# Squared key norms from the diagonal of the key products on VectorE instead of squares and products with ones

### What is the reference?

```python
def _l2norm(x):
    return x * lax.rsqrt(jnp.sum(x * x, axis=-1, keepdims=True) + EPS)

qd = _l2norm(qd.reshape(Bn, L, DN_HEADS, DN_DK)) * (DN_DK ** -0.5)
kd = _l2norm(kd.reshape(Bn, L, DN_HEADS, DN_DK))
...
kb = k * beta[..., None]
lower = jnp.where(strict, jnp.einsum('bnihd,bnjhd->bnhij', kb, k) * decay, 0.0)
tmat = jax.lax.linalg.triangular_solve(lower + eye, ...)
```

### Which lines change?

The squares of the keys and their products with ones are left out for the prompt tokens; the 8 sample tokens keep them. The squared norm of a prompt key is taken from the diagonal of the key products in PSUM: VectorE multiplies the four blocks of a half by the identity into U's place, sums each row, adds epsilon, inverts and multiplies by beta, in a new function `weigh` that stands ahead of `lower` for each half. The root on GpSimd waits for both halves.

```diff
--- before.py
+++ after.py
@@ -962,7 +962,7 @@
         qs_ps, o2_ps = (x[3][:, i, :] for i in range(2))
         ssq_ps = [bankp[1][:, 0:NT + 1], x[2][:, 0, 0:NT + 1]]
         S = semaphores(nc, m, "dn", "ba_done gates_stepped dve_step g_ready gc_done act_gates gates_ready projected "
-                       "evac_act ssq_done ssq_kept weight_ready root_ready tap0 conv_done silu_done squared "
+                       "evac_act ssq_done ssq_kept k_summed weight_ready root_ready tap0 conv_done silu_done squared "
                        "R_done decay_ready KK_done U_ready QK_done kv_turned kv_ready "
                        "aT_ready turned_T Tt_ready T_ready Us_ready M_done M_copied TMt_done blocks_ready "
                        "Uc_ready T_updated Tt_updated ks_done qs_done X_ready qs_scaled v_done vn_copied o2_done "
@@ -1074,7 +1074,7 @@
                     else:
                         pe.wait_ge(S["evac_act"], 12 * h + 5)
                     pe.wait_ge(S["squared"], 2 * h + w + 1)
-                    for t in range(NT + 1):
+                    for t in range(0 if w else NT, NT + 1):
                         n = P if t < NT else NB
                         mm = nc.tensor.matmul(ssq_ps[w][0:n, t:t + 1], sqs[:, t * P:t * P + n], m.ones[:, 0:1],
                                               start=True, stop=True)
@@ -1321,7 +1321,8 @@
                         act.wait_ge(S["ssq_done"], 2 * h + 1)
                     elif h:
                         act.wait_ge(S["TMt_done"], 12 * h)
-                    nc.scalar.activation(sqs, cm[:, h % 2, WPOS[part], :], ACT.Square).then_inc(S["squared"], 1)
+                    at = slice(0, TOK) if part == "q" else slice(SEQ, TOK)
+                    nc.scalar.activation(sqs[:, at], cm[:, h % 2, WPOS[part], at], ACT.Square).then_inc(S["squared"], 1)
 
                 def exponentiate(h, u):
 
@@ -1495,25 +1496,29 @@
                 def keep_sums(h, w):
 
                     dve.wait_ge(S["ssq_done"], 2 * h + w + 1)
-                    nc.vector.tensor_scalar(m.norm_s[:, w, h:h + 1], ssq_ps[w][0:NB, NT:NT + 1], EPS, None, ALU.add)
+                    ins = nc.vector.tensor_scalar(m.norm_s[:, w, h:h + 1], ssq_ps[w][0:NB, NT:NT + 1], EPS, None, ALU.add)
                     if w:
-                        nc.vector.tensor_scalar(nq[:, h % 2], ssq_ps[w][:, 0:NT], EPS, EPS * DK, ALU.add, ALU.mult
-                                                ).then_inc(S["ssq_kept"], 1)
-                        return
-                    if h:
-                        dve.wait_ge(S["root_ready"], h)
-                    nc.vector.tensor_scalar(nk, ssq_ps[w][:, 0:NT], EPS, None, ALU.add).then_inc(S["ssq_kept"], 1)
-                    dve.wait_ge(S["ssq_kept"], 2 * h + 1)
-                    step(nc.vector.reciprocal(inv_nk, nk))
-                    nc.vector.tensor_tensor(weight[:, h % 2], beta[:, :, h], inv_nk, ALU.mult
-                                            ).then_inc(S["weight_ready"], 1)
-                    dve.wait_ge(S["weight_ready"], h + 1)
-
-                def lower(h, u):
-
+                        ins = nc.vector.tensor_scalar(nq[:, h % 2], ssq_ps[w][:, 0:NT], EPS, EPS * DK, ALU.add, ALU.mult)
+                    ins.then_inc(S["ssq_kept"], 1)
+
+                def weigh(h, u):
+
+                    own = slice(4 * u, 4 * u + 4)
                     if h:
                         dve.wait_ge(S["M_done"], 12 * h)
+                        dve.wait_ge(S["root_ready"], h)
                     dve.wait_ge(S["KK_done"], 2 * h + u + 1)
+                    step(nc.vector.tensor_tensor(half(U_, u), x[2], bcast(m.ident.unsqueeze(1), [P, 4, P]), ALU.mult))
+                    step(nc.vector.tensor_reduce(inv_nk[:, own], half(U_, u), AX.X, ALU.add))
+                    nc.vector.tensor_scalar(nk[:, own], inv_nk[:, own], EPS, None, ALU.add).then_inc(S["k_summed"], 1)
+                    dve.wait_ge(S["k_summed"], 2 * h + u + 1)
+                    step(nc.vector.reciprocal(inv_nk[:, own], nk[:, own]))
+                    nc.vector.tensor_tensor(weight[:, h % 2, own], beta[:, own, h], inv_nk[:, own], ALU.mult
+                                            ).then_inc(S["weight_ready"], 1)
+                    dve.wait_ge(S["weight_ready"], 2 * h + u + 1)
+
+                def lower(h, u):
+
                     dve.wait_ge(S["decay_ready"], 8 * h + 4 * (u + 1))
                     for c in range(4 * u, 4 * u + 4):
                         ins = nc.vector.scalar_tensor_tensor(out=U_[:, c, :], in0=x[2][:, c - 4 * u, :],
@@ -1545,6 +1550,7 @@
                     elif slot in taps:
                         conv_taps(h, *taps[slot])
                     if slot in (14, 17):
+                        weigh(h, slot // 17)
                         lower(h, slot // 17)
                     elif slot in (15, 18):
                         first_Tt(h, slot // 18)
@@ -1680,7 +1686,7 @@
 
                 def root(h):
 
-                    pool.wait_ge(S["ssq_kept"], 2 * h + 1)
+                    pool.wait_ge(S["k_summed"], 2 * h + 2)
                     if h:
                         pool.wait_ge(S["kv_ready"], 4 * h)
                     nc.gpsimd.tensor_tensor(root_nk, nk, plus_half, ALU.pow).then_inc(S["root_ready"], 1)
```

### Where does the old version spend its time?

How to read it: one execution, slowest core, us unless ns; L and a number is a source line. 1 busy time by engine, 2 the same in 40 slices (tenths; PEclk the granted TensorE clock), 3 DMA queues, 4 the chain that set the end, 5 groups by cost and what they waited for, 6 DMA issues and landing times. The chain is left out here.

```text
span 2864.9 us, 37486 instructions
## 1 busy us (share of the span) xinstructions
PE 2698.2 (94%) x15153; PEld 1821.4 (64%) x15153; DVE 943.1 (33%) x2004; ACT 557.3 (19%) x1309; POOL 395.1 (14%) x438
## 2 busy tenths in 40 slices
PE   6999999999899999999999889999997599999993
PEld 3555677667667777777777778888754344444441
DVE  4444344334334453344445241221123311111113
ACT  2122122212132232223222231111000011111110
POOL 3111211121221221112112100000000000000002
PEclk9999999999999999999999599999999699999997
DMA  6112211312101110111011356640211599999995
GB/s 242 38 37 81 87 45 53 92 53 78 49 5 27 32 32 1 32 32 31 1 32 32 121 180 213 215 151 23 89 68 36 221 421 423 421 424 413 411 408 210
DMA packets 162502, 398.08 MB, mean 139 GB/s; under 512 B 11579, under 2 KB 102971, under 8 KB 150019
## 3 DMA queue, kind: packets, MB, share of 16 engines
q1 hardware_dynamic: 147842, 361.14, 33.9%
q0 software_dynamic: 6176, 21.83, 2.0%
q10 hardware_dynamic: 8336, 13.03, 1.2%
HBM read 323.02 MB, written 73.14 MB: 138 GB/s over the span
## 5 line engine op out<-in xcount | busy, mean ns | idle before, releaser
L483 PE MATMUL at_p<-ring,hT 128*128 128x512 f32 x1152 | 539.2, 615 | 1.1 <-PEq L2846 1.1
L1064 PE MATMUL dn_p<-hT,ring 128*128 128x344 f32 x1536 | 476.0, 454 | 0.0
L483 PEld LDWEIGHTS at_p<-ring,hT 128*128 128x128 f32 x1152 | 304.1, 274 | 167.3 <-issue 90.8
L1064 PEld LDWEIGHTS dn_p<-hT,ring 128*128 128x128 f32 x1536 | 277.7, 190 | 116.5
L2015 PE MATMUL mx_prod<-hT,ring 128*128 128x256 f32 (+1 forms) x1024 | 232.8, 381 | 3.0 <-PEq L2846 3.0
L2015 PEld LDWEIGHTS mx_prod<-hT,ring 128*128 128x128 f32 x1024 | 194.4, 190 | 31.2 <-issue 3.1
L2015 PE MATMUL mx_prod<-oBT,ring 128*128 128x256 f32 (+1 forms) x512 | 118.2, 385 | 3.7 <-DMA ring<-in_w_out_b 3.7
L1677 POOL TENSOR_SCALAR ring<-ring,conv_w 128x1024 f32<-128x1024 f32 x24 | 68.3, 2847 | 364.2 <-ACT ring L1309 364.2
L2688 PE MATMUL ex_ps_g<-ring,ex_xT 128*128 128x512 f32 x256 | 115.0, 602 | 0.0
L2715 PE MATMUL ex_y_ps<-ring,ex_hidT 128*128 128x512 f32 x256 | 114.1, 599 | 0.0
L2701 PE MATMUL ex_ps_l<-ring,ex_xT 128*64 128x512 f32 x512 | 113.4, 595 | 0.0
(11 more groups left out here) (463 smaller groups left out, 3438.4 us busy)
## 6 DMA issues: line engine op xcount, KB each, us to landing
ring<-in_w_e_gate SPq DMA_DIRECT2D x32, 2048.0 KB, 13.6
ring<-in_w_e_up SPq DMA_DIRECT2D x32, 2048.0 KB, 15.6
ring<-in_w_e_down SPq DMA_DIRECT2D x32, 2048.0 KB, 17.3
y_scratch<-tails SPq DMA_DIRECT2D x16, 2048.0 KB, 8.4
ring<-in_w_in SPq DMA_DIRECT2D x13, 2048.0 KB, 14.4
ring<-in_w_in SPq DMA_DIRECT2D x32, 512.0 KB, 7.0
mx_w_a<-in_w_out_a SPq DMA_DIRECT2D x32, 256.0 KB, 2.7
y_scratch<-ex_y ACTq DMA_DIRECT2D x16, 512.0 KB, 11.3
```

Of the source, the lines that this page charges most:

```text
L483: mm = nc.tensor.matmul(bank, perm_tokens(m.hT, g, t, k), weights[:, k, :], start=(k == 0), stop=(k == KD - 1))
L1064: mm = nc.tensor.matmul(bankp[j][:, 0:C3], weights[:, k, WPOS[part], :], m.hT[:, k, j * C3:(j + 1) * C3], start=(k == 0), stop=(k == KD - 1))
```

### How long did it take before?

| what | before |
|---|---|
| median of 3 runs | 2871.8 us (2871.08 to 2873.15) |
| profiled execution, its time | 2866.65 us |
| its span | 2864.9 us |
| TensorE matmul busy | 2698.2 us (94%) |
| VectorE busy | 943.1 us (33%) |
| ScalarE busy | 557.3 us (19%) |
| GpSimd busy | 395.1 us (14%) |
| TensorE, 1271 to 1347 us (one head) | 75.89 of 76.00 us busy, full granted clock |
| VectorE, same stretch | 27.54 us busy |

### Faster or slower?

Slower: a run takes 0.65% more time than it did.

The changed kernel took 2890.2 us (median of 5 runs, 2887.8 to 2894.5) against 2871.8 us (median of 5 runs, 2869.8 to 2878.1). The ratio is 1.0065 with a 95% interval of 1.0052 to 1.0078: slower by 18.4 us. The profiled execution, with a span of 2892.8 us, is the slowest of its five, and the one of before (2866.65 us) is faster than all five of its kernel, so their spans differ by more than the medians do (27.9 us).

What follows compares the result with a forecast made beforehand. TensorE, busy throughout the DeltaNet stage at full clock, was taken as the bound: only its work and waits count. Seven heads at +0.9 us (+6 us) and a 1.8 us gain in the first gave +4 us: 2876 us, range 2871 to 2885.

Steps and rivals of the forecast that it cites:

- The 16 passes of the key sums saved: TensorE, DeltaNet stage: 16 of 18 passes of the key square sums go, saving about 1.77 us per head.
- VectorE's added work: VectorE, between key products and U: identity product 0.69 us, reduction 0.69 us, three small steps 0.65 us; about 2.05 us per half.
- A new wait of 0.6 us for the first half, and the whole 2.05 us for the second: TensorE waiting for U: 1.45 us of slack leaves 0.6 us in the first half; the second, already waiting 0.26 us, has none.
- The balance of waits against passes: TensorE, all eight heads: +6 us from seven heads beside a recurrence, the first head gaining 1.8 us; sum +4 us.
- the balance per head: TensorE, seven heads overlapping a recurrence: new waits of 0.6 and 2.05 us less 1.77 us of passes saved, +0.9 us each.
- The strongest way to a clearly slower kernel: GpSimd's power (1.66 us) slows VectorE's last small product; second U some 1.4 us later, seven times; 2886 us; chance a quarter.

### Why was the prediction wrong?

The forecast was 2876 us, at most 2885; the kernel took 2890.2 us. **The main cause of the loss is TensorE's clock.** The change makes VectorE deliver the second half of U 2.05 us later in each head; TensorE then waits 2.32 us in place of 0.26 us right ahead of the 18 one-column passes of the query square sums, and in each of seven heads its granted clock fell from 1.00 to 0.50 during or just behind these passes, which cost 1.7 or 3.4 us each time. In the profiled execution, the slowest of its five, that took 20.5 us. By the mean granted clock of all executions the changed kernel lost 14 us more to the clock than the old one (132.9 against 118.6 us) and needed only 3 us more beside it; the kernel got slower by 18.4 us, as the medians have it. With useless products filling most of the same wait, VectorE's work unchanged, the kernel went from 0.65% to 0.15% slower than the old one, and the loss to the clock in the profiled executions from 20.5 to 6.8 us; with the wait filled whole, no drop stood behind any of the seven waits.

- *The 16 passes of the key sums saved, 1.77 us per head.* About right, 1.88 us: two passes in 0.10 us stand where 18 took 1.98 us.
- *VectorE's added work, 2.05 us per half.* Right: the product with the identity began at 1334.73 us and U at 1336.78 us. The product took 0.68 us, the reduction 0.69 us.
- *A new wait of 0.6 us for the first half, and the whole 2.05 us for the second.* Right for the second, which grew by 2.06 us for the weight loads; the first measured 0.30 us for the matmuls and 0.82 us for the weight loads, with the forecast between them.
- *The balance of waits against passes, +4 us.* About right: with the wait filled by four products and no lower clock behind it, the kernel was 5.2 us slower than the old one (2877.6 against 2872.4 us), and by the mean clock of all executions the changed kernel needs 3 us more beside what the clock took.
- *The step that failed: the balance per head, "0.6 + 2.05 - 1.77 = +0.9 us, seven times".* It priced a wait of TensorE at its length. Behind the longer wait came another 1.7 or 3.4 us per head, as the clock fell. I had read that TensorE was busy "throughout there, at full clock", and took the clock as a fixed property of the stretch; with waits of 0.26 us it held in all seven heads of the old kernel, with 2.32 us it fell in all seven of the changed one. I put this term at nothing; it was 14 us over all executions (20.5 us in the profiled one), more than three times the +4 us that I forecast in all.
- *The strongest way to a clearly slower kernel: GpSimd's power, which forms the root of the norms, would hold up VectorE's last small product, and the kernel would end at 2886 us.* It did not happen: that product took 0.16 us in all 16 halves, the power beside it or not. That 2886 us lies near the result is luck.

The Trainium skill (TensorE: Matmul & The Clock Gate, Part 1: The HAM clock gate) states that the clock gate follows how busy TensorE has been and that the unthrottled clock has to be earned by activity. This case's traces agree in the main: full clock while the projections ran without gaps, 0.50 behind a wait of 2.3 us followed by one-column passes. One drop, with the query sums moved, stood behind one-column passes without any wait.

The late U delays nothing else that counts. With the query sums moved behind a third of the gate projection, so that the second U comes as late as in the changed kernel but TensorE does not wait for it, the kernel took 2864.0 us, 0.30% faster than the old one (ratio 0.9970, 0.9959 to 0.9982). With the second half's norms put back to squares and products with ones, and only the first half read from the diagonal, it took 2867.3 us (0.9983, 0.9973 to 0.9992), and its profiled execution shows no drop of the clock in any head. The reverse holds too: a delay of three VectorE products ahead of the second U, put into the old kernel, cost 30 us where the wait alone is 15.3 us; by the mean clock of its executions 16 us of the 30 went to the clock.

### What carries over to other kernels?

When a change makes a fully busy TensorE wait, price the wait twice: once by its length, and once by what the engine may run behind it at half clock. Look at what follows the wait: here a wait of 0.8 us of the weight loads ahead of 128- and 344-column work brought no drop of the clock in any head, one of 0.6 us ahead of one-column passes brought a drop in four heads of seven, and one of 2.3 us ahead of these passes in all seven (2.4 us in the old kernel: in five), at 1.7 or 3.4 us each. The remedy is order rather than less work: moving the consumer of the late result behind work that is ready turned the same change from 18 us slower to 9 us faster.

### What did the runs show of the hardware that was not expected?

- The drop is not a matter of the wait alone. Three products in the wait left 0.59 us of it, and the clock still fell behind four of seven; four products left none, and it fell behind none. With the query sums moved, TensorE did not wait at all, and it fell behind them in one head of seven. With a wait of 2.44 us in the old kernel it fell in five heads of seven. What decides between two heads of the same kernel these runs don't show.
- A drop within the heads cost 1.7 us or 3.4 us of TensorE's time, as the sums of the granted clock show it, in the changed kernel as in the old one with a delay.
- VectorE's product of 128x4 elements with two SBUF operands took 0.16 us beside GpSimd's power (1.66 us), while one of 128x256 (line 1534 of the kernel before) took 0.43 us alone and 1.37 us beside GpSimd's mask product, in all eight heads. The Trainium skill (SBUF — State Buffer, Who interferes with whom) states that a VectorE instruction with two SBUF inputs contends with a GpSimd instruction that reads SBUF, and that the port pair which the two engines share is an exclusive lock. The mask product agrees; the power, which reads SBUF too, held nothing up, and the measurement decides.
